# Fewer warm-up products, gates moved ahead of a key turn, and the residual sum moved to TensorE

**Profiler page.** The page is one execution under the profiler, slowest core; times in us unless marked ns, Lnnn a source line. Parts: engine busy times, 40 slices in busy tenths (PEclk is TensorE's granted clock), DMA queues, the critical chain, the costliest instruction groups (busy, mean ns, idle before and its releaser), DMA issues.

```text
span 174.5 us, 2008 instructions; the slowest of 8 cores (168.0 to 174.5 us)
## 1 busy us (share of the span) xinstructions
PE 163.9 (94%) x774; PEld 87.5 (50%) x774; DVE 68.1 (39%) x133; ACT 67.9 (39%) x107; POOL 24.7 (14%) x44
## 2 busy tenths in 40 slices
PE   7999999999999799988999899999999999999950
PEld 7988886866873258566652333333333233333310
DVE  2799907496379957899122300000000000000030
ACT  3799472429949979793510101110011001110011
POOL 1366102001002986000001010000000000000001
PEclk9999999999999999999999988888888888888886
DMA  4999999999999999999999999999999999994002
GB/s 70 309 310 321 354 270 367 329 342 355 325 317 321 349 336 359 342 300 282 319 303 358 302 359 344 332 357 338 342 366 329 332 359 336 353 292 162 0 0 60
DMA packets 9976, 51.93 MB, mean 298 GB/s; under 512 B 1264, under 2 KB 1648, under 8 KB 4464
## 3 DMA queue, kind: packets, MB, share of 16 engines
q1 hardware_dynamic: 9888, 51.68, 89.5%
q10 hardware_dynamic: 80, 0.13, 0.2%
HBM read 51.54 MB, written 0.26 MB: 297 GB/s over the span
## 4 chain that ended last, share of the span: by engine, by line
issue 41%; PE 34%; DVE 11%; ACT 9%; POOL 3%; POOLq 0%; ACTq 0%; DVEq 0%
PE ps L366 6%; PE ps L606 5%; PE ps L432 4%; PE ps L435 4%; PE ps L438 4%; DVE hidden L942 3%; ACT gate_i L723 2%; PE ps L384 2%; PE ps L378 2%; PE ps L381 2%; DVE gate_i L940 2%; ACT decay_a L729 1%; ACT gate_r L731 1%; DVE split L841 1%; PE ps L481 1%
## 5 line engine op out<-in xcount | busy, mean ns | idle before, releaser
L366 PE MATMUL ps<-raw,u 128*64 128x512 f32 x64 | 34.1, 687 | 0.5 <-DVE u L1065 0.5
L366 PE MATMUL ps<-raw,f 128*64 128x512 f32 x64 | 34.4, 700 | 0.0
L367 PE MATMUL ps<-raw,f 128*64 128x512 f32 x64 | 34.4, 700 | 0.0
L367 PE MATMUL ps<-raw,u 128*64 128x512 f32 x64 | 34.1, 687 | 0.0
L1072 DVE TENSOR_TENSOR y<-ps,h 128x512 f32<-128x512 f32 x1 | 0.7, 692 | 66.2 <-PE ps L367 66.2
L366 PEld LDWEIGHTS ps<-raw,f 128*64 128x64 f32 x64 | 10.0, 157 | 22.6 <-issue 22.6
L366 PEld LDWEIGHTS ps<-raw,u 128*64 128x64 f32 x64 | 9.4, 153 | 20.3 <-issue 19.5
L306 POOL TENSOR_TENSOR rstd<-mean_sq,minus_half 128x1 f32<-128x1 f32 x4 | 2.2, 550 | 97.7 <-DVE mean_sq L976 97.7
L810 ACT ACTIVATE f<-ps 128x512 f32<-128x512 f32 x4 | 2.4, 597 | 33.5 <-PE ps L569 33.5
L378 PE MATMUL ps<-split,u_hi 128*128 128x512 f32 x48 | 14.5, 411 | 0.0
L381 PE MATMUL ps<-split,u_hi 128*128 128x512 f32 x48 | 13.6, 391 | 0.0
(11 more groups left out here) (139 smaller groups left out, 253.9 us busy)
## 6 DMA issues: line engine op xcount, KB each, us to landing
raw<-w_stream_dram SPq DMA_DIRECT2D x43, 1024.0 KB, 19.5
xt<-x_cols_dram SPq DMA_DIRECT2D x8, 256.0 KB, 6.8
raw<-lru_blocks_dram SPq DMA_DIRECT2D x8, 256.0 KB, 7.1
raw<-w_stream_dram SPq DMA_DIRECT2D x2, 512.0 KB, 30.1
gate_w<-gate_w_dram SPq DMA_DIRECT2D x1, 256.0 KB, 14.3
xo<-x_own_dram SPq DMA_DIRECT2D x1, 256.0 KB, 8.0
final_gain<-final_g_dram SPq DMA_DIRECT2D x2, 128.0 KB, 7.6
bias<-bias_table_dram SPq DMA_DIRECT2D x1, 196.0 KB, 14.5
```

Of the source, the lines that this page charges most:

```text
L366: pe.matmul(dst[0:OWN, :], act, weights[:, first_col:first_col + COLS], start=first, stop=last)
L367: return pe.matmul(dst[OWN:P, :], act, weights[:, first_col + COLS:first_col + 2 * COLS], start=first, stop=last)
```

**Starting point.**

- time, median of 3: 176.86 us
- profiled execution's own time: 176.39 us
- its span, slowest core (core 3): 174.5 us
- spans of cores 0, 1: 168.0, 170.7 us at a granted clock of 0.994, 0.987
- spans of cores 2 to 7: 173.7 to 174.5 us at 0.917 to 0.919
- TensorE, VectorE, ScalarE, GpSimd busy: 94%, 39%, 39%, 14%
- granted clock, 96 to 100, 100 to 104, 104 to 112 us: 1.00, 0.91, 0.81
- DMA share, 130 to 170 and 160 to 168 us: 0.72, 0.00
- last VectorE addition of squares ends; row sums start: 21.76 us; 25.23 us
- ScalarE table load for the gates of block 2: 59.88 us, 1.28 us long
- squares of the last sum end; their mean on VectorE starts: 169.36 us; 169.95 us

**Reference program.**

```python
u = rms_norm(h, norm1_g);  q, k, v, xl, gl = split(u @ w_in)
attn = dilated_attention(rope(q), rope(k), v)          # 8 heads of 64
lru = gelu(gl) * rg_lru(causal_conv(xl))                # 8 blocks of 64, gates by 64x64 products
h = h + concat(rms_norm(attn), rms_norm(lru)) @ w_out
f = square(relu(rms_norm(h, norm2_g) @ w_mlp_up))       # 4096 wide
h = h + f @ w_mlp_down
return rms_norm(h, final_g)
```

**Modification.**

- 18 warm-up products in place of 25.
- The gates of channel block 2 come ahead of the first key turn on TensorE.
- The residual `h` is put into the MLP's output bank by two half-array products with the identity, ahead of the MLP; the VectorE addition and its tile `y` go, ScalarE squares straight from the bank, and VectorE multiplies the bank by the final gain once the squares are done.
- Only the identity is loaded; GpSimd builds the selector from it.
- The final gain is loaded to 16 rows of each half, and ScalarE issues six copies on the chip that spread it to the other 48 rows of each.

```diff
@@ -28,6 +28,7 @@
 MASKED = -1e30
+GAIN_ROWS = 16
 
...
@@ -258,7 +259,7 @@
                 load_lru_block(kb)
-            sp.dma_start(consts[:, :], eye_sel).then_inc(eye_in, 16)
+            sp.dma_start(ident, eye).then_inc(eye_in, 16)
             load(UNIT_K)
...
@@ -279,8 +280,8 @@
             for hf in range(2):
-                sp.dma_start(final_gain[hf * OWN:(hf + 1) * OWN, :], final_g[:, hf * COLS:(hf + 1) * COLS].to_broadcast([OWN, COLS]))\
-                  .then_inc(final_gain_in, 16)
+                sp.dma_start(final_gain[hf * OWN:hf * OWN + GAIN_ROWS, :], final_g[:, hf * COLS:(hf + 1) * COLS].to_broadcast([GAIN_ROWS, COLS]))\
+                  .then_inc(gain_rows_in, 16)
             for k in range(10, UNITS - UNIT_MLP):
...
@@ -310,6 +311,11 @@
                     .then_inc(own_ready, 1)
+
+            pool.wait_ge(eye_in, 16)
+            halves = ident.rearrange("p (h s) -> p h s", s=OWN)
+            pool.tensor_tensor(sel.rearrange("p (h s) -> p h s", s=OWN), halves[:, 0:1, :].to_broadcast([P, 2, OWN]),
+                               halves[:, 1:2, :].to_broadcast([P, 2, OWN]), ALU.add).then_inc(sel_ready, 1)
 
...
@@ -411,7 +417,7 @@
                 pe.wait_ge(rstd_ready, 1)
-                pe.wait_ge(eye_in, 16)
+                pe.wait_ge(sel_ready, 1)
                 pe.matmul(bank(OWN_SPREAD)[:, TILES:TILES + 1], sel[OWN:P, :], rstd[OWN:P, TILES - 1:TILES], start=True, stop=True)\
...
@@ -554,6 +560,11 @@
                     last.then_inc(h_turned, 1)
+
+            def add_residual():
+
+                for hf in range(2):
+                    pe.matmul(bank(DOWN)[half_of(hf), :], ident[:, half_of(hf)], h[:, :], start=True, stop=False)
 
...
@@ -594,7 +605,7 @@
                     last = two_halves(bank(DOWN), f[:, p, q % CB, q // CB, :], n, 2 * k * COLS,
-                                      p == 0 and q == 0, p == PANEL_PAIRS - 1 and q == 2 * CB - 1)
+                                      False, p == PANEL_PAIRS - 1 and q == 2 * CB - 1)
                     if k == 1:
...
@@ -606,7 +617,7 @@
             pe.wait_ge(consts_ready, 1)
-            keep_warm(2, 25)
+            keep_warm(2, 18)
             lru_input(range(6))
...
@@ -618,8 +629,8 @@
             own_input(range(KB))
+            gates(2)
             turn_keys(0)
-            gates(2)
             values_of(range(1))
...
@@ -648,6 +659,7 @@
             turn_h()
+            add_residual()
             pe.wait_ge(u2_ready, 2)
...
@@ -804,6 +816,13 @@
 
+            def spread_final_gain():
+
+                act.wait_ge(gain_rows_in, 32)
+                for hf in range(2):
+                    for at in range(hf * OWN + GAIN_ROWS, (hf + 1) * OWN, GAIN_ROWS):
+                        act.dma_start(final_gain[at:at + GAIN_ROWS, :], final_gain[hf * OWN:hf * OWN + GAIN_ROWS, :]).then_inc(final_gain_in, 16)
+
             def square_up(p):
...
@@ -812,9 +831,11 @@
                 square_up(p)
-
-            act.wait_ge(y_ready, 1)
-            act.activation(squares[:, :], y[:, :], ACT.Square, accum_out=sum_sq[:, FIN:FIN + 1]).then_inc(y_squared, 1)
+                if p == 0:
+                    spread_final_gain()
+
+            act.wait_ge(mlp_used, UNITS - UNIT_MLP)
+            act.activation(squares[:, :], bank(DOWN), ACT.Square, accum_out=sum_sq[:, FIN:FIN + 1]).then_inc(y_squared, 1)
             act.wait_ge(y_gained, 1)
...
@@ -1069,10 +1090,9 @@
             dve.wait_ge(mlp_used, UNITS - UNIT_MLP)
-            dve.tensor_tensor(y[:, :], bank(DOWN), h[:, :], ALU.add).then_inc(y_ready, 1)
-            dve.wait_ge(final_gain_in, 32)
-            dve.wait_ge(y_ready, 1)
-            dve.tensor_tensor(y_out[:, :], y[:, :], final_gain[:, :], ALU.mult).then_inc(y_gained, 1)
+            dve.wait_ge(final_gain_in, 16 * 2 * (OWN // GAIN_ROWS - 1))
+            dve.wait_ge(y_squared, 1)
+            dve.tensor_tensor(y_out[:, :], bank(DOWN), final_gain[:, :], ALU.mult).then_inc(y_gained, 1)
             mean_square(HALF_SUM, FIN, D_MODEL, y_summed, y_mean)
```

More of the change, by code:

```diff
@@ L69, in layer_kernel @@
 def layer_kernel(nc, x_cols, x_own, lru_blocks, w_stream, params_in, gate_w_in, final_g,
-                 eye_sel, bias_table, rope_table, out):
+                 eye, bias_table, rope_table, out):
     f32, f32r = mybir.dt.float32, mybir.dt.float32r
@@ L125, in layer_kernel @@
         gl_arg = sb("gl_arg", [P, CB * OWN])
-        conv_in, hidden, gate_r, gate_i, decay_a, f, z_rows, h, y, y_out, squares = place(
+        conv_in, hidden, gate_r, gate_i, decay_a, f, z_rows, h, y_out, squares = place(
             "recurrence", 2 * (5 * SEQ + CONV_WIDTH - 1),
@@ L130, in layer_kernel @@
              ("decay_a", [P, 2, SEQ])],
-            [("f", [P, PANEL_PAIRS, CB, 2, OWN]), ("z_rows", [P, 2, COLS]), ("h", [P, COLS]), ("y", [P, COLS]), ("y_out", [P, COLS]),
+            [("f", [P, PANEL_PAIRS, CB, 2, OWN]), ("z_rows", [P, 2, COLS]), ("h", [P, COLS]), ("y_out", [P, COLS]),
              ("squares", [P, COLS])])
@@ L162, in layer_kernel @@
         last_half_in = sem("last_half_in")
-        final_gain_in, xo_in = sem("final_gain_in"), sem("xo_in")
+        final_gain_in, gain_rows_in, xo_in = sem("final_gain_in"), sem("gain_rows_in"), sem("xo_in")
         eye_in, params_sem, rope_in, bias_in, gate_w_sem = (
@@ L167, in layer_kernel @@
         pool_step, dve_step = sem("pool_step"), sem("dve_step")
-        consts_ready, pad_zeroed = sem("consts_ready"), sem("pad_zeroed")
+        consts_ready, pad_zeroed, sel_ready = sem("consts_ready"), sem("pad_zeroed"), sem("sel_ready")
         hi_done, lo_done = sem("hi_done"), sem("lo_done")
@@ L194, in layer_kernel @@
         z_ready, up_turned, f_ready = sem("z_ready"), sem("up_turned"), sem("f_ready")
-        y_ready, y_squared, y_summed, y_mean, y_gained, rstd3_ready, final_done = (
-            sem("y_ready"), sem("y_squared"), sem("y_summed"), sem("y_mean"), sem("y_gained"), sem("rstd3_ready"), sem("final_done"))
+        y_squared, y_summed, y_mean, y_gained, rstd3_ready, final_done = (
+            sem("y_squared"), sem("y_summed"), sem("y_mean"), sem("y_gained"), sem("rstd3_ready"), sem("final_done"))
         ATT, LRU, N2, FIN, OWN_SCALE = 4, 5, 6, 7, 8
@@ L1144 @@
     eye = np.eye(P, dtype=np.float32)
-    sel = np.tile(np.eye(OWN, dtype=np.float32), (2, 2))
     shared = {
@@ L1150 @@
         "gate_w": gate_w, "final_g": a(final_g).reshape(1, -1),
-        "eye_sel": np.concatenate([eye, sel], axis=1),
+        "eye": eye,
     }
```

**Outcome.** New time over old: 0.9698, so faster.

The changed kernel took 171.75 us, the median of 4 runs (170.96, 171.37, 172.13 and 185.61), against 176.86 us before (176.81 to 176.96, 4 runs): a ratio of 0.9698, 95% interval 0.9618 to 0.9777.

The account below looks back on a forecast made before the run. It took a chain hopping between TensorE and other engines up to the MLP, then TensorE unwaiting at clock 0.81, then a short tail, as the bound. 1.4 + 0.9 + 0.5 - 0.1 = 2.7 us gave 174.2 us, range 173.3 to 175.6.

Parts of the forecast that it names:

- the granted clock of 0.81 in the MLP: MLP on TensorE: said to run without a wait at this clock; no term for a change of it in the sum.
- That the weight stream does not bind: MLP: weight loading was said to go quiet some microseconds before the last product, so it sets no limit.
- The warm-up: Front of the kernel on TensorE: seven products (14 matmuls) fewer at the fast pace, 1.4 us gained.
- The gates: Channel block 2's gates, 1.09 us, fill TensorE's 1.2 us wait for the first roped keys; 0.9 us gained.
- All steps ahead of the MLP together: Everything before the MLP: gains of 1.4 and 0.9 us less a 0.1 us charge, 2.2 us in all.
- The residual products' own cost: Just ahead of the MLP: a half-array pair costs 0.43 us, mostly inside a 0.5 us wait; 0.1 us charged.
- The tail: Behind the MLP: the VectorE addition and hand-over go, 0.73 us, about 0.2 is given back; net 0.5 us gained.
- The way to the other side: Denser front drops the clock to 0.81 near 80 us, not 102; costs 3.8 us, giving 178.0; chance of slower 0.04.

**Why the prediction was right in direction and wrong in size.**

**The main cause.** Most of the gain is TensorE's clock in the MLP. In the traces of the kernel before and after, on what is called the first chip here, three of four pairs of cores ran it at a granted clock of 0.81 before and none did after. On core 3 the MLP went from 70.36 to 63.88 us; that is 6.48 us, and the span lost 6.5. What keeps the clock is that the two residual products fill the pause of 0.52 us just ahead of the MLP. Further runs, on what seems to be a second chip, showed that this fall comes by chance to pairs of cores: in 54 of 236 with the kernel before. With products of the same kind put into that pause and nothing else changed, 0 of 48 pairs fell there and the kernel took 174.85 us against 176.53. With the residual products one group later, and the pause open, 7 of 24 pairs fell and it took 177.33 us.

**The step that failed.** The forecast took the granted clock of 0.81 in the MLP as a property of the kernel that the change would leave alone, gave it no term in the sum, and named a change of it only as the way to a slower kernel. The runs showed that the change keeps it at 1.00, worth about 4.3 us of the 5.1 by the estimate below. The trace before held the warning: two of eight cores ran the same instructions at 1.00 and ended 6.5 and 3.8 us earlier than the slowest, at 168.0 and 170.7 us. A state that some cores of one execution have and others do not may be open to tipping. 174.2 us was forecast and 171.75 measured, below the range of 173.3 to 175.6.

**How the 5.1 us split (an estimate).** The traced run before took 1.9 us more than its slowest span (176.39 and 174.5). Had the kernel before kept its clock everywhere, its slowest core would have been the one at 170.7 us, so 172.6. That gives about 4.3 us to the clock and 0.8 to the rest. The second chip agrees on the rest: without a fall 175.15 us before and 174.17 changed, 0.98 apart. The clock was worth less there, 1.7 us (176.87 with a fall, 175.15 without), and the whole gain was 2.7 us in the medians. So 5.1 us is the gain of one chip on which three pairs had fallen in the trace before; luck has a part in its size.

**That the weight stream does not bind.** The forecast said so because the stream went quiet some microseconds before the last product. It was read from a core whose clock had fallen. At full clock it does: 5.1 us of waits for weights on the slowest core after, and 4.0 and 5.4 on the two cores before that kept their clock. This caps what any microsecond ahead of the MLP is worth.

**The warm-up.** 1.4 us was forecast for the seven products fewer, at the fast pace of the trace before. The first real product began 0.96 us earlier in the mean of the cores (8.38 and 7.42 us). The fast pace, 7 matmuls in 0.5 us and not 4, does not set in at a fixed time: on core 5 it came at about 4.0 us before and 7.1 after, and its first real product began only 0.11 us earlier; on core 2 it came at 5.5 and 4.0, and the gain was 2.14. Alone, 18 products in place of 25 brought nothing without a fall (175.08 against 175.15 us); in the changed kernel 25 in place of 18 cost 0.66. The likely reason is that the MLP waits for weights, 9.1 us on the slowest core with 18 alone; that was not tested by itself.

**The gates.** The forecast was 0.9 us won by putting the gates of channel block 2 into the wait for the first roped keys. That wait did go, from 1.2 to 0.2 us, but the pause moved: TensorE now waits 2.0 us for the roped own rows. On core 3 TensorE came there 1.8 us sooner and GpSimd's rope ended 0.99 us later, though it began 0.86 sooner. Two of its operations grew from 0.31 and 0.32 to 1.29 and 1.18 us, while VectorE's split of the value weights, now 1.8 us earlier, runs at the same time. The Trainium skill, "SBUF — State Buffer", section "Who interferes with whom", says that a VectorE instruction with two inputs in SBUF contends with a GpSimd instruction that reads SBUF; the trace agrees, with 1.29 against 0.31 us. In three of eight cores the clock went to 0.50 behind the pause, for 3.4 us. The net is a loss: with the old order back, the changed kernel took 173.34 us in place of 174.17, and the new order alone took 176.43 in place of 175.15 (all without a fall).

**All steps ahead of the MLP together.** 2.2 us was forecast; the MLP began 0.46 us earlier in the mean (97.28 and 96.82 us).

**The residual products' own cost.** Forecast 0.1 us; from the first turn of `h` to the MLP it is 0.33 more (1.34 to 1.67). The forecast priced the pair at 0.43 us, but that is the time of one matmul on each half, and a float32 product is two. The pair took 0.91 us (97.14 to 98.05), of which 0.52 fell into the old wait.

**The tail.** Forecast 0.5 us, measured 0.55 on core 3 from the last product to the end.

**The way to the other side.** A denser front was to make the clock fall to 0.81 near 80 us, and the time rise to 178.0. No core of the trace after fell there, and closing the pause ahead of the MLP did the opposite.

**What stays open.** Why a pause of 0.5 us ahead of the densest stage brings the fall, when the one of 0.6 us just before it, ahead of the turns of `h`, stands in the kernels that keep their clock too. In the two traces that hold falls, all ten fallen cores waited 0.6 us there; of the six others three did too, and three waited 1.2 to 1.4. Whether the length of either pause or what follows it decides was not tried. Closing the pause is shown on the kernel before. In the changed kernel itself, opening it again (the residual back on VectorE) brought 4 falls in 40 pairs against 0 in 28, which is too few to tell apart, and the new warm-up and gate order may help a little. A pair at 0.83 throughout was seen 3 times in 184 pairs with the pause closed and once in 392 with it open; that is too rare to say whether the change makes it likelier, and each costs more than 10 us. Nor is it known why the fall came in three pairs at once in the one trace before on the first chip and in 54 of 236 on the second.

**What to carry to other kernels.**

When cores of one execution differ in granted clock on the same instructions, count the clock as something that the schedule can tip, and price both outcomes. Try filling a short pause right ahead of a long dense stage with products, even ones whose result is thrown away: here that moved the median by 1.7 us. Where the slower clock comes by chance, count it over many runs before naming a cause. Before removing a wait, look for the next producer on the path, and read whether a stage waits for data from a core at full clock.

**What the runs showed of the hardware.**

- The granted clock fell to 0.81 some 4.5 us into the MLP (97.52 to about 102 us on core 3 before), and stayed there to the end of it. The fall came to pairs of cores and by chance, in 54 of 236 pairs with the kernel before. The Trainium skill, "TensorE: Matmul & The Clock Gate", section "Seeing it yourself", tells of a peak-current limiter that takes a whole die to 13/16 of the clock once three of its cores run dense matmuls. The level agrees, 0.81; the whole die does not: cores 0 and 1 kept 1.00 while 2 and 3 fell. With the pause closed the fall did not come in 182 of 184 pairs, three of which were at 0.83 throughout; in the trace of the changed kernel on the first chip, all eight cores entered the MLP at 1.00 and stayed there from 100 to 140 us.
- A fall costs less than the slower matmuls alone would. On the second chip runs with one took 176.87 us against 175.15. At full clock the MLP waits for weights instead: 8.6 us on the slowest core with the pause filled, and none on the fallen cores before.
- After the pause of 2.0 us the clock went to 0.50 for 3.4 us in some cores (0, 3 and 5) and not in the others of the same execution. After a wait of 2.6 us for weights core 7 shows the same within the MLP: 0.83 in the mean from 150 to 160 us, which is again 3.4 us at 0.50.
- The clock can go to 0.50 at the entry to the MLP too, with the pause open or closed. In the changed kernel's trace on the second chip (pause closed) core 7 was at 0.57 from 96 to 100 us, after a wait of 2.0 us ahead of the turns of `h`. With the gate order alone (pause open) core 0 was at 0.57 from 100 to 104 us, after a wait there of 2.3 us. So this is not tied to the open pause.
